# Attention stages beside an expert gather: the next item's scores issued behind the gather's matmuls instead of ahead of them

**Profiler page.** How to read it: one execution, slowest core, us unless ns; L and a number is a source line. 1 busy time by engine, 2 the same in 40 slices (tenths; PEclk the granted TensorE clock), 3 DMA queues, 4 the chain that set the end, 5 groups by cost and what they waited for, 6 DMA issues and landing times. The chain is left out here.

```text
span 3964.2 us, 51160 instructions
## 1 busy us (share of the span) xinstructions
PE 3050.7 (77%) x18686; PEld 1576.1 (40%) x18686; DVE 2371.0 (60%) x6158; ACT 917.2 (23%) x2506; POOL 1157.2 (29%) x1029
## 2 busy tenths in 40 slices
PE   5975596846797765989999865979899876676666
PEld 4853395712354311633555522634465531111111
DVE  6557645476446687458545578457645578655554
ACT  2113332112111112127321111126412111111111
POOL 0000000034333444323333332323333344444443
PEclk8997698977898877977999987968999987666666
DMA  5520002389999999989999997977999999999998
GB/s 215 188 70 1 5 4 83 108 331 402 372 380 371 418 413 410 392 323 347 396 389 373 363 399 266 411 281 262 374 412 379 360 404 402 418 419 418 420 420 353
DMA packets 207064, 1263.90 MB, mean 319 GB/s; under 512 B 25748, under 2 KB 28948, under 8 KB 72356
## 3 DMA queue, kind: packets, MB, share of 16 engines
q0 software_dynamic: 147456, 1073.81, 67.5%
q1 hardware_dynamic: 59368, 186.95, 12.6%
HBM read 1256.17 MB, written 4.46 MB: 318 GB/s over the span
## 5 line engine op out<-in xcount | busy, mean ns | idle before, releaser
L243 POOL DMA_INDIRECT held_z<-in_experts,held_expert x512 | 578.2, 1129 | 1272.2 <-PE held_acc L263 909.7
L263 PE MATMUL held_acc<-held_z,held_diag 64*64 64x512 f32 x4096 | 691.4, 770 | 279.9 <-ACT held_diag L289 257.3
L263 PE MATMUL held_acc<-held_pair,held_diag 64*64 64x512 f32 x4096 | 683.7, 761 | 245.2 <-ACT held_diag L289 243.0
L243 POOL DMA_INDIRECT held_pair<-in_experts,held_expert x512 | 575.2, 1123 | 1015.2 <-PE held_acc L263 943.7
L309 DVE CUSTOM_DVE_ANT_0 held_pair<-held_pair,held_hrow 128x1024 f32<-128x1024 f32 x512 | 625.6, 1224 | 372.5 <-DMA held_pair<-in_experts,held_expert 364.1
L309 DVE CUSTOM_DVE_ANT_0 held_z<-held_z,held_hrow 128x1024 f32<-128x1024 f32 x512 | 625.4, 1223 | 367.4 <-DMA held_z<-in_experts,held_expert 363.8
L289 ACT ACTIVATE held_diag<-held_bands,held_weight 128x64 f32<-128x64 f32 x1024 | 347.6, 340 | 1459.1 <-DVE held_weight L304 1459.1
L263 PEld LDWEIGHTS held_acc<-held_z,held_diag 64*64 64x64 f32 x4096 | 134.9, 156 | 692.0 <-ACT held_diag L289 559.1
L263 PEld LDWEIGHTS held_acc<-held_pair,held_diag 64*64 64x64 f32 x4096 | 132.8, 154 | 663.9 <-ACT held_diag L289 568.1
L282 ACT ACTIVATE held_bent<-held_dot 128x2 f32<-128x2 f32 x512 | 104.0, 203 | 717.8 <-DVE held_dot L309 700.5
L1774 PE MATMUL c_ps<-held_hT,c_w 128*128 128x256 f32 x640 | 153.6, 395 | 0.0
(11 more groups left out here) (499 smaller groups left out, 4043.7 us busy)
## 6 DMA issues: line engine op xcount, KB each, us to landing
pgh_w<-in_w_in SPq DMA_DIRECT2D x38, 512.0 KB, 8.0
p2h_w<-in_w_in SPq DMA_DIRECT2D x36, 512.0 KB, 7.8
p_raw<-in_w_in SPq DMA_DIRECT2D x34, 512.0 KB, 3.5
p_w_ada<-in_w_ada SPq DMA_DIRECT2D x16, 1024.0 KB, 6.2
c_w<-in_w_query SPq DMA_DIRECT2D x20, 512.0 KB, 4.6
held_z<-in_w_in SPq DMA_DIRECT2D x20, 512.0 KB, 7.9
c_w<-in_w_peer_q SPq DMA_DIRECT2D x20, 512.0 KB, 7.8
ada_w<-in_w_ada SPq DMA_DIRECT2D x4, 2048.0 KB, 18.7
```

The lines of the kernel that those rows point to most:

```text
L243: pool.indirect_dma_start(self.pair[m % BUFS], None, self.layers[t // TT][0], bass.IndirectOffsetOnAxis(ap=self.expert[:, t % TT, s:s + 1] ...
L263: last = pe.matmul(self.sum_of(i)[to * BAND:(to + 1) * BAND], diag[band, :], up[band, turn * WIDE:(turn + 1) * WIDE], start=s == 0, stop=s ...
```

**Old kernel.**

- time, median of 3: 3962.89 us (3956.72 to 3966.02)
- the profiled execution: 3966.02 us, its span 3964.2 us
- granted TensorE clock, mean: 0.833
- PE busy: 3050.7 us (77%)
- DVE busy: 2371.0 us (60%)
- ACT busy: 917.2 us (23%)
- POOL busy: 1157.2 us (29%)
- DMA queue of the gather: 1073.81 MB, 67.5% of 16 engines' span

**Task.**

```python
def second_block(x, mem, ...):
    ...
    o_fox = fox_attention(fq, fk, fv, log_f)         # causal, 8 heads of 64, with a forget bias
    o_swa = swa_attention(sq, sk, sv, sinks, slopes) # window of 128, 8 heads, with sinks
    o_mem = memory_attention(mq, mk, mv)             # 4 heads of 128 over 256 memory rows
    ...
    x = x + peer_ffn_2(rmsnorm(x, norm2_g), ...)

# the PEER layer of either block, one chunk of tokens
a = jnp.einsum('cd,ced->ce', h_c, u[e_c])            # u[e_c]: gathered rows "down"
act = gelu(a) * g_c
out = jnp.einsum('ce,ced->cd', act, v[e_c])          # v[e_c]: gathered rows "up"
```

**Patch.** PE's loop in `attention_stage` scored item 0 ahead of the loop, and item step + 1 behind the values and ahead of the beats of a step. Now each step begins with the scores of its own item. The score of item s thus moves from ahead of the beats of step s - 1 to behind them. All waits and all other engines' code are the same.

```diff
@@ -930,14 +930,13 @@
                                          start=j == 0, stop=j == len(vs) - 1)
                     last.then_inc(summed, 1)
 
-                score(0)
                 for step in range(N + 4):
+                    if step < N:
+                        score(step)
                     if 2 <= step < N + 2:
                         turn(step - 2)
                     if 3 <= step < N + 3:
                         weigh_values(step - 3)
-                    if step + 1 < N:
-                        score(step + 1)
                     beats.pe(pe, step)
 
             @block.scalar
```

**Effect.** Change in run time: +0.65%.

| | before | after |
|---|---|---|
| time, median of 5 runs each | 3962.89 us | 3985.33 us (3980.39 to 3996.19) |
| ratio to before | | 1.0065, 95% interval 1.0044 to 1.0087 |
| first attention stage with beats, from its first score to the second group of gate matmuls (L645) behind it | 161.9 us | 177.6 us |
| second such stage | 189.4 us | 194.1 us |

The change made the kernel 0.65% slower, 22 to 26 us. The profiled execution is 25.2 us longer in its span, and the two stages are 15.7 + 4.7 = 20.4 us of it. Ahead of the first stage lie +5.4 us, between the stages -5.9, behind the second +5.3.

A forecast was written before the change was run, and what follows sets the result against it. It took PE to bound the causal parts, VectorE the last part and transfers the time afterwards. Two-beat steps 6 us, perhaps 2 us for causal items, about half hidden: 4 us lost, 3967 us, range 3955 to 3983.

The forecast's parts named there:

- the place and the kind of the loss: Only the two attention stages with gather beats (131 and 189 us) change; cost only where an engine waits, no work added.
- Later stages gave nothing back: Behind the two stages the transfers set the pace (DMA share 0.98 from 2830), so nothing gives the loss back.
- most ordinary steps at the full clock: Last part of a stage: scores moved behind the 1.1 us of gather matmuls still end before VectorE reads them at 2769.22.
- 0.47 us for a two-beat step: Two-beat step: scores behind the second gather group end at 2766.42, VectorE starts at 2765.95, so 0.47 us lost.
- 12 such steps at 0.5 us: Both stages, about 50 beats in 44 steps each: some 12 two-beat steps in all, 6 us if none is hidden.
- perhaps 2 us for causal items: Narrow causal items at the full clock: perhaps 2 us more; about half of the whole sum hidden behind busy PE.
- PE is busy, so the order inside its queue is free there: Parts with causal heads: PE busy 59.4 of 60 and 89.5 of 99 us, so reordering its queue costs nothing.
- The way to the other side: Gather matmuls free their buffer one score earlier, POOL feeds transfers sooner: about 8 us saved, 3955 us; unlikely, faster 0.11.

**Why the prediction was wrong.**

The prediction was 3967 us, 4 us slower than before, with 3983 as its upper bound; the measured median is 3985.33, 0.65% slower. The main cause has two parts. A beat is one share of the expert gather; it puts one group of eight gather matmuls into TensorE's (PE's) queue, and some steps carry two. First, in the steps with two beats the scores now stand behind gather matmuls that wait for the diagonal of weights that ScalarE makes, and VectorE waits for the scores, longest where the granted clock falls. Second, in the memory items (the eight items of the memory heads at the end of each attention stage) a ring of waits through the single output bank closed. With the scores of the two-beat steps put back alone, the ratio went from 1.0065 to 1.0025; with those of the memory items alone, to 1.0041; with both, to 1.0015 (0.9997 to 1.0034). By these ratios the two-beat steps cost 0.26 to 0.40% (10 to 16 us) and the memory items 0.10 to 0.24% (4 to 10 us), each uncertain by 0.2 to 0.3%. So the times show the first part, and the second rests on the traces.

**Right: the place and the kind of the loss.** The change acts only in the two attention stages that carry beats, and it costs by idle time of VectorE, not by work. The profiled execution grew by 25.2 us, 20.4 of them in these stages. Later stages gave nothing back.

**Right for most ordinary steps at the full clock: they are free in themselves.** Away from the memory items and the two-beat steps, most steps at the full clock took the same time before and after within 0.05 us (3.26 and 3.26, 3.55 and 3.55, 4.73 and 4.73). At the start of a stage, where the clock was mostly 0.50, they were not free: the first two steps took 7.4 us in the first stage and 11.0 in the second, before 5.7 and 9.0. Nor are they wholly neutral elsewhere: with only the scores of memory items and two-beat steps behind the beats, and all others ahead, the kernel was 0.36% slower, not 0.65%, as a late score was in part made up by an early one in the next step.

**Right in its size for one step, wrong as the price of all: 0.47 us for a two-beat step.** The prediction took one such step of the window heads and moved the scores behind the second group of gather matmuls, all at the full clock. Its sum was 12 such steps at 0.5 us, 6 us, with perhaps 2 us for causal items, of which it took half. When only these scores and the memory items' were late, and the clock stayed at 1.00 in that step, VectorE waited 0.45 us there, and the step with its follower took 8.5 us. In the kernel after the change, the granted clock was 0.69 in these two steps, the second group took 1.62 us where it had taken 1.09, the scores 1.22 where they had taken 0.70, VectorE waited 1.50 us, and the two steps took 11.0 us against 8.1. With such scores put back ahead, the time fell by 10 to 16 us, for ten such steps (five with a score to move in each stage, not six). In an execution of the unchanged kernel the clock fell in this same step too, to 0.79, and the two steps still took 8.1 us: here the scores issued ahead left slack that covered the fall. The fall was shorter, and not every fall is covered: behind another two-beat step of the unchanged kernel the next step took 5.26 us at a clock of 0.66 in one execution and 3.19 at 1.00 in the other.

Why the clock fell stays open. PE had idled 1.10 and 1.48 us just ahead of the fall. But with the very same idle times it held at 1.00 in the kernel with only these scores late, and with 0.48 and 1.48 us it held in one execution of the unchanged kernel and fell in the other. Over all traces it was below 0.90 in a two-beat step or its follower in 19 of 32 cases with these scores behind the beats and in 8 of 32 with them ahead. So falls were more common with late scores, and a fall needs no late score. The Trainium skill, in "TensorE: Matmul & The Clock Gate", Part 1, "What's actually happening", says that the clock is let through at half or full rate according to how busy TensorE has been; the two levels seen agree (0.70 and 1.22 us for the same scores).

**Wrong: "PE is busy, so the order inside its queue is free there".** The prediction said this of the parts with causal heads. In the causal part of stage two, at the full clock, the first two-beat step took 5.56 us after and 4.62 before, the second 5.93 and 4.62 (0.36 of it came back in the next step). PE had been busy 85.69 of 85.70 us in this part before, but a queue that is full on average still stops where its next instruction waits for a diagonal. With the scores ahead, PE had work for that time. In stage one the first two-beat step and the three steps behind it took 21.2 us at a mean clock of 0.60, before 12.4 us at 1.00.

**Missing: a third dependence, 8.2 us in the memory items, of which about 4 us stayed.** The prediction priced who waits for the scores and who waits for the gather matmuls, and put every other wait at nothing; its rows showed no instruction of a memory item, and its window of stage one (131 us, where the stage is 161.9) ended inside them. There the one output bank makes the value matmuls wait until VectorE has copied the item before, and VectorE's program puts that copy behind its reading of the newest scores. As long as the scores were a step early, this was harmless. Issued at the start of the same step, they closed a ring: score 0.70 us, 1.46 us until the reading and the copy behind it are done and the value matmuls start, 0.61 until the gather matmuls, 1.02 until the next score, 3.79 us in all. The period went from 2.57 to 3.79 us and the seven rounds of these items from 20.0 and 20.4 us to 24.3 us, at clock 1.00 in all cases. Moving VectorE's copy ahead of its reading, with PE's order left as changed, brought them to 20.6 and 20.8 us. So not the lateness of the scores but the ring is the cost. The rest of each stage behind these items took 1.3 and 2.6 us less than before, 3.9 us in all: VectorE waited less there for gathered rows to land (5.1 and 5.0 us against 6.4 and 7.1), most likely as the slow items had left the transfers time to catch up. That leaves 4.3 us, and putting these scores ahead when those of the two-beat steps already were changed the time by 0.10%, 4 us. The Trainium skill, in "TensorE: Matmul & The Clock Gate", Part 2, "Step-by-step: what each phase is for", says that only weight loads are pulled ahead while matmuls stay in program order; the trace agrees, since the gather matmuls and the next score stand behind the value matmuls that wait 1.24 us.

**The way to the other side did not come.** Gather matmuls that free their buffer earlier could have fed the transfers sooner. As the prediction said, VectorE hardly waited for landed rows within the items; such waits stood at the end of each stage (6.4 and 7.1 us before). The DMA share fell instead, from 0.96 to 0.85 in the window items of stage two, where the same work took 62.6 us and not 57.3.

**What stays open.** With both groups of scores ahead, 0.15% (6 us) may be left, or nothing. The slower first two steps of each stage, 3.9 us in all in that kernel, could be most of it; no run put these scores back alone. An unchanged kernel's stages differed by 5 us between two traces (161.9 and 156.6, 189.4 and 184.6 us), and the causal part of stage two took from 76.4 to 87.7 us by where the clock rose, so one trace can't settle a rest of this size. No run held the clock fixed, so what the falls alone cost over the whole kernel is not shown either.

**What to carry to other kernels.**

When an instruction moves in one engine's queue, follow every wait of the instructions that it now precedes or follows, also on the other engines whose programs are left as they are: a wait that was always met early can close a ring once its partner is a step later. Look for buffers with a single copy first, as rings close there, and for steps that carry twice the usual load, as the slack of an ordinary step says nothing about them. Price such a step at the slower granted clock as well: the slack that the reorder uses up may be what covered a fall (the same step and its follower took 8.1 us at 1.00 and at 0.79 with the scores ahead, 8.5 us at 1.00 and 11.0 at 0.69 with them behind). And look behind a slowed part before its loss is added up: here 3.9 of 8.2 us came back in the stretch behind it, where VectorE waited for transfers.

**What was unexpected of the hardware.**

Steps at the full clock repeated within 0.1 us, but for a few (the last memory items took 2.56 or 2.57 us in all four traces that score them ahead of the beats, and 3.77 to 3.79 us in all three that score them behind with VectorE's order unchanged). The places where the granted clock fell or rose moved between executions of one kernel, whose stages differed by 5 us. PE's idle times just ahead of a step did not tell what the clock would do: 1.10 and 1.48 us stood ahead of a fall to half the clock in one kernel and of a clock that held in another, and 0.48 and 1.48 us likewise in two executions of the same kernel.
